# Gate and up with hi and lo of x as one 512-column operand, and the TensorE operands lowest in memory

### What is the reference?

```python
def swiglu(x, w_in, w_out):
    gate, up = jnp.split(x @ w_in, 2, axis=-1)
    return (jax.nn.silu(gate) * up) @ w_out

def first_block(...):                       # 2 layers
    x = layer_norm(DN_ALPHA * x + 0.5 * swiglu(x, ffn1_in[l], ffn1_out[l]), ...)
    x = layer_norm(DN_ALPHA * x + hybrid_mixer(x, ...), ...)
    x = layer_norm(DN_ALPHA * x + 0.5 * swiglu(x, ffn2_in[l], ffn2_out[l]), ...)

def second_block(...):                      # 2 layers
    x = x + merged @ w_o[l]                 # three mixers, gated
    x = x + (jax.nn.silu(gt) * up) @ w_ffn_out[l]
```

### What does the change do?

hi and lo of x lie side by side in one tile `xT`. For a piece of w_hi, one matmul moves all 512 columns (hi | lo) into a whole bank, and one of w_lo moves the 256 columns of hi into its first half. Gate and up have two banks each; per step ScalarE copies the second halves (gate, up) to SBUF and VectorE adds the first halves to them, ahead of tanh and the products. At the end of a feed-forward the last step's up, h, hi and lo are made in two halves of 128 positions, and one quarter of the step-9 down product is moved ahead of the last down product. `xT`, `w_hi`, `w_lo`, `hT`, `last` and the mixers' operands are allocated first, `w_raw` and `x` after them.

```diff
-        w_raw = sb("w_raw", [P, RING, CH])
+        xT = sb("xT", [P, KT, 2, SEQ], F32R)
+        xT_hi, xT_lo = xT[:, :, 0, :], xT[:, :, 1, :]
         w_hi = sb("w_hi", [P, RING + 1, CH], F32R)
         w_lo = sb("w_lo", [P, RING + 1, CH], F32R)
+        ...                                  # hT, last, oT, conv, pool ... now here
+        w_raw = sb("w_raw", [P, RING, CH])
         x = sb("x", [P, TT, DM])
-        xT_hi = sb("xT_hi", [P, KT, SEQ], F32R)
-        xT_lo = sb("xT_lo", [P, KT, SEQ], F32R)
...
-                                mm = three(pe, A[s][:, q * SEQ:(q + 1) * SEQ], w_hi[:, slot(ph, i + h), c:c + P],
-                                           w_lo[:, slot(ph, i + h), c:c + P], xT_hi[:, 4 * h + t, :],
-                                           xT_lo[:, 4 * h + t, :], h == 0 and q == 0 and t == 0, h == 1 and t == 3)
+                                pe.matmul(banks[:, q, :], w_hi[:, at, c:c + P], xT[:, kt, :, :].rearrange("p u c -> p (u c)"),
+                                          start=h == 0 and t == 0, stop=h == 1 and t == 3, skip_group_check=True)
+                                mm = pe.matmul(banks[:, q, 0:SEQ], w_lo[:, at, c:c + P], xT_hi[:, kt, :], start=False,
+                                               stop=h == 1 and t == 3, skip_group_check=True)
...
-            down(31, 0, False, False, hT_hi, hT_lo)
-            pe.wait_ge(hT_lo_done, f * FJ + FJ)
+            down(31, 0, both, False, False, hT_hi, hT_lo)
+            down(31, 1, (0,), False, False, hT_hi, hT_lo)
+            pe.wait_ge(hT_lo_done, f * HT_STEPS + FJ)
             pe.wait_ge(lo_done, chunk_no(g, 32) + RING)
-            down(32, 0, False, True, last_hi, last_lo, (acc_ready, acc_ready))
-            down(31, 1, False, False, hT_hi, hT_lo).then_inc(chunk_used, 1)
-            down(32, 1, False, True, last_hi, last_lo, (acc_ready, chunk_used))
+            down(32, 0, both, False, True, last_hi, last_lo, (acc_ready, acc_ready))
+            down(31, 1, (1,), False, False, hT_hi, hT_lo).then_inc(chunk_used, 1)
+            pe.wait_ge(hT_lo_done, f * HT_STEPS + (FJ + 1))
+            down(32, 1, both, False, True, last_hi, last_lo, (acc_ready, chunk_used))
...
+            def gate_low(k):
+                act.wait_ge(gu_ready, f * FJ + (k + 1))
+                act.wait_ge(t1_done, f * TH_STEPS + (k + 1))
+                act.activation(g_sb[:], gate_banks[:, :, SEQ:], ACT.Copy).then_inc(gl_copied, 1)
+            def up_low(k, used):
+                act.wait_ge(chunk_used, used)
+                act.wait_ge(h_ready, f * H_STEPS + (k + 1))
+                act.activation(u_sb[:], up_banks[:, :, SEQ:], ACT.Copy).then_inc(ul_copied, 1)
...
+            def gate(k):
+                dve.wait_ge(gl_copied, f * GATE_STEPS + k)
+                dve.tensor_tensor(g_sb[:], gate_banks[:, :, 0:SEQ], g_sb[:], ALU.add).then_inc(gate_summed, 1)
+                ...
+            def up(k, no, cols=slice(0, SEQ)):
+                dve.wait_ge(ul_copied, f * GATE_STEPS + k)
+                u = u_sb[:, :, cols]
+                dve.tensor_tensor(u, up_banks[:, :, 0:SEQ][:, :, cols], u, ALU.add).then_inc(up_summed, 1)
+                ...
...
             prefetch(0)
             if before_last is not None:
                 before_last()
-            step(FJ - 1, g, 30)
-            hT(FJ - 1, last_hi, last_lo)
+            gate(FJ - 1)
+            for tok in range(TT):
+                up(FJ - 1, FJ - 1 + tok, slice(tok * P, (tok + 1) * P))
+            for tok in range(TT):
+                c = slice(tok * P, (tok + 1) * P)
+                dve.wait_ge(hT_hi_done, f * HT_STEPS + (FJ + tok))
+                dve.tensor_tensor(last_lo[:, :, c], ...).then_inc(hT_lo_done, 1)
             prefetch(1)
```

More of the change, by code:

```diff
@@ L108, in bank @@
             return ctx.enter_context(nc.psum_tensor(name, [P, PANEL], F32))
-        A = [bank("bankA0"), bank("bankA1")]
+        gate_banks = ctx.enter_context(nc.psum_tensor("bankG", [P, 2, PANEL], F32))
+        up_banks = ctx.enter_context(nc.psum_tensor("bankU", [P, 2, PANEL], F32))
         O = [bank(f"bankO{i}") for i in range(4)]
-        T = [bank("bankT0"), bank("bankT1")]
-        w_raw = sb("w_raw", [P, RING, CH])
+        A = [gate_banks[:, 0, :], up_banks[:, 0, :]]
+        T = [gate_banks[:, 1, :], up_banks[:, 1, :]]
@@ L116, in build_program @@
+        xT = sb("xT", [P, KT, 2, SEQ], F32R)
+        xT_hi, xT_lo = xT[:, :, 0, :], xT[:, :, 1, :]
         w_hi = sb("w_hi", [P, RING + 1, CH], F32R)
         w_lo = sb("w_lo", [P, RING + 1, CH], F32R)
+        with ExitStack() as down:
+            hT_hi = sb("hT_hi", [P, 2, SEQ], F32R, scope=down)
+            hT_lo = sb("hT_lo", [P, 2, SEQ], F32R, scope=down)
+            last_hi = sb("last_hi", [P, 2, SEQ], F32R, scope=down)
+            last_lo = sb("last_lo", [P, 2, SEQ], F32R, scope=down)
@@ new lines, in build_program @@
+        oT_hi = {"B": sb("oT_hiB", [P, 4, SEQ], F32R)}
+        oT_lo = {"B": sb("oT_loB", [P, 4, SEQ], F32R)}
+        with ExitStack() as channels:
+            conv_hi = sb("conv_hi", [P, 2, SEQ], F32R, scope=channels)
+            conv_lo = sb("conv_lo", [P, 2, SEQ], F32R, scope=channels)
+            pool_hi = sb("pool_hi", [P, 2, SEQ], F32R, scope=channels)
+            pool_lo = sb("pool_lo", [P, 2, SEQ], F32R, scope=channels)
+            z_pad = sb("z_pad", [P, 2, 2 + SEQ], scope=channels)
+            run_b = sb("run_b", [P, 2, LAG + SEQ], scope=channels)
+            inv_count = sb("inv_count", [P, 2, SEQ], scope=channels)
+            conv_taps = sb("conv_taps", [P, 2, 3], scope=channels)
+            wf_raw = sb("wf_raw", [P, KT, HEADS], scope=channels)
+            wf = sb("wf", [P, KT, 2 * HEADS], F32R, scope=channels)
+            qk_gain = sb("qk_gain", [P, 2, HD], scope=channels)
+            forget = sb("forget", [P, 4, TT, HEADS], scope=channels)
@@ L118, in build_program @@
+        oT_hi["C"] = sb("oT_hiC", [P, 4, SEQ], F32R)
+        oT_lo["C"] = sb("oT_loC", [P, 4, SEQ], F32R)
+        with ExitStack() as early:
+            ka_T = sb("ka_T", [P, 4, SEQ], scope=early)
+            rope_tmp = sb("rope_tmp", [P, PANEL], scope=early)
+        oT_hi["A"] = sb("oT_hiA", [P, 4, SEQ], F32R)
+        oT_lo["A"] = sb("oT_loA", [P, 4, SEQ], F32R)
+        w_raw = sb("w_raw", [P, RING, CH])
         x = sb("x", [P, TT, DM])
-        xT_hi = sb("xT_hi", [P, KT, SEQ], F32R)
@@ L140, in build_program @@
             th_sb = sb("th_sb", [P, 512], scope=ff)
[L141 to L144, removed]
+            g_sb = sb("g_sb", [P, 2, SEQ], scope=ff)
+            u_sb = sb("u_sb", [P, 2, SEQ], scope=ff)
             pos_i = sb("pos_i", [P, TT], I32, scope=ff)
@@ L172, in build_program @@
             qb_T = sb("qb_T", [P, 4, SEQ], scope=mx)
[L173 to L197, removed]
         q2_T, k2_T = qi_T, qc_T
@@ L233, in build_program @@
         t1_done = sem("t1_done")
+        gl_copied = sem("gl_copied")
+        gate_summed = sem("gate_summed")
+        ul_copied = sem("ul_copied")
+        up_summed = sem("up_summed")
         h_ready = sem("h_ready")
@@ L444, in sp_ffn, with down @@
             load_out(g, 32, FJ - 1)
-        H_STEPS = FJ + 1
+        GATE_STEPS, UP_STEPS = FJ - 1, FJ
+        TH_STEPS, H_STEPS, HT_STEPS = FJ + 1, FJ + 2, FJ + 1
         def pe_ffn(pe, ph, src):
             g, f = G[ph], FFNS.index(ph)
-            def down(i, tok, first, last, hi, lo, done=None):
-                for n in range(2):
+            def down(i, tok, columns, first, last, hi, lo, done=None):
+                for n in columns:
                     mm = pe_part(pe, slot(ph, i), O[2 * tok + n], tok, 0, 2, first, last, hi, lo, col=n * PANEL, pitch=DM)
@@ L459, in down, with gate_up @@
                 return mm
-            def gate_up(gg, i, between=None):
+            def gate_up(gg, i, k, between=None):
                 for h in range(2):
@@ L465, in gate_up @@
                     pe.wait_ge(lo_done, chunk_no(gg, i + h) + RING)
-                    for s in range(2):
+                    for s, banks in enumerate((gate_banks, up_banks)):
+                        if h == 0:
+                            if s == 0:
+                                pe.wait_ge(gate_summed, f * GATE_STEPS + (k - 1))
+                            else:
+                                pe.wait_ge(up_summed, f * UP_STEPS + (k - 1))
                         for q in range(2):
@@ L469, in gate_up @@
                                 c = t * PANEL + s * 256 + q * P
-                                mm = three(pe, A[s][:, q * SEQ:(q + 1) * SEQ], w_hi[:, slot(ph, i + h), c:c + P],
-                                           w_lo[:, slot(ph, i + h), c:c + P], xT_hi[:, 4 * h + t, :],
-                                           xT_lo[:, 4 * h + t, :], h == 0 and q == 0 and t == 0, h == 1 and t == 3)
+                                at, kt = slot(ph, i + h), 4 * h + t
```

(116 more changed lines are left out.)

### What does the profiler show before the change?

How to read it: one execution, slowest core, us unless ns; L and a number is a source line. 1 busy time by engine, 2 the same in 40 slices (tenths; PEclk the granted TensorE clock), 3 DMA queues, 4 the chain that set the end, 5 groups by cost and what they waited for, 6 DMA issues and landing times.

```text
span 2119.4 us, 31387 instructions
## 1 busy us (share of the span) xinstructions
PE 2053.3 (97%) x12476; PEld 1818.6 (86%) x12476; DVE 1239.4 (58%) x1237; ACT 904.9 (43%) x1014; POOL 268.7 (13%) x209
## 2 busy tenths in 40 slices
PE   7998999999999999999999999899999999999999
PEld 6997778888998999778887998698889989888998
DVE  5555694566557555686466555565655565466554
ACT  3443355533443343345533433354444443544342
POOL 0000650010000000461010000412100012230000
PEclk9999999999999999999999999899999999999999
DMA  7555333355554555533455555344655553545553
GB/s 240 187 189 184 120 128 131 138 202 177 184 189 162 199 187 185 163 134 101 138 199 191 190 184 179 110 142 171 206 169 188 188 166 120 184 166 191 178 184 113
DMA packets 248901, 358.13 MB, mean 169 GB/s; under 512 B 24560, under 2 KB 164464, under 8 KB 248816
## 3 DMA queue, kind: packets, MB, share of 16 engines
q1 hardware_dynamic: 248816, 356.95, 50.2%
HBM read 355.85 MB, written 1.05 MB: 168 GB/s over the span
## 4 chain that ended last, share of the span: by engine, by line
PE 86%; DVE 8%; POOL 3%; ACT 2%; issue 1%; DMA 0%; SPq 0%; DVEq 0%; POOLq 0%; ACTq 0%
PE bankA L364 16%; PE bankA L366 15%; PE bankA L365 15%; PE bankO L364 11%; PE bankO L366 11%; PE bankO L365 11%; DVE w_lo L358 2%; PE bankO L817 1%; PE bankT L817 1%; ACT w_hi L348 1%; DVE x L657 1%; DVE x L654 1%; DVE stats L639 1%; POOL rope_tmp L1131 1%; DVE xT_lo L413 1%
## 5 line engine op out<-in xcount | busy, mean ns | idle before, releaser
L358 DVE TENSOR_TENSOR w_lo<-w_raw,w_hi 128x2048 fp32r<-128x2048 f32 (+1 forms) x330 | 765.5, 2328 | 488.0 <-ACT w_hi L348 488.0
L348 ACT ACTIVATE w_hi<-w_raw 128x2048 fp32r<-128x2048 f32 (+1 forms) x330 | 624.7, 1900 | 539.5 <-PE bankA L366 412.9
L364 PE MATMUL bankA<-xT_hi,w_hi 128*128 128x256 f32 x1984 | 562.0, 283 | 0.0
L366 PE MATMUL bankA<-xT_hi,w_lo 128*128 128x256 f32 x1984 | 561.1, 283 | 0.0
L365 PE MATMUL bankA<-xT_lo,w_hi 128*128 128x256 f32 x1984 | 561.0, 283 | 0.0
L364 PEld LDWEIGHTS bankA<-xT_hi,w_hi 128*128 128x128 f32 x1984 | 380.1, 192 | 3.4 <-issue 0.7
L365 PEld LDWEIGHTS bankA<-xT_lo,w_hi 128*128 128x128 f32 x1984 | 380.2, 192 | 2.8
L366 PEld LDWEIGHTS bankA<-xT_hi,w_lo 128*128 128x128 f32 x1984 | 380.2, 192 | 0.0
L364 PE MATMUL bankO<-w_hi,xT_hi 128*128 128x512 f32 x480 | 191.1, 398 | 10.6 <-DVE w_lo L358 5.2
L364 PE MATMUL bankO<-w_hi,hT_hi 128*128 128x512 f32 x480 | 189.8, 395 | 0.0
L365 PE MATMUL bankO<-w_lo,hT_hi 128*128 128x512 f32 x480 | 189.7, 395 | 0.0
(11 more groups left out here) (318 smaller groups left out, 2470.2 us busy)
## 6 DMA issues: line engine op xcount, KB each, us to landing
w_raw<-in_w_in_dram SPq DMA_DIRECT2D x184, 512.0 KB, 4.4
w_raw<-in_ffn_in_dram SPq DMA_DIRECT2D x176, 512.0 KB, 4.6
w_raw<-in_ffn_out_dram SPq DMA_DIRECT2D x88, 512.0 KB, 3.9
w_raw<-in_w_ffn_in_dram SPq DMA_DIRECT2D x88, 512.0 KB, 4.5
w_raw<-in_w_ffn_out_dram SPq DMA_DIRECT2D x44, 512.0 KB, 3.9
w_raw<-in_w_out_dram SPq DMA_DIRECT2D x16, 512.0 KB, 4.1
w_raw<-in_w_o_dram SPq DMA_DIRECT2D x16, 512.0 KB, 4.2
w_raw<-in_w_br_b_dram SPq DMA_DIRECT2D x8, 512.0 KB, 4.2
```

The lines of the kernel that those rows point to most:

```text
L348: act.activation(cut(w_hi, slot(ph, i), n), cut(w_raw, i % RING, n), ACT.Copy).then_inc(hi_done, 1)
L358: dve.tensor_tensor(cut(w_lo, slot(ph, i), n), cut(w_raw, i % RING, n), cut(w_hi, slot(ph, i), n).bitcast(F32), ALU.subtract).then_inc(lo_ ...
L364: pe.matmul(dst, hi, whi, start=start, stop=False, skip_group_check=True)
L366: return pe.matmul(dst, lo, whi, start=False, stop=stop, skip_group_check=True)
```

### What were the times without the change?

| | |
|---|---|
| time, median of 3 | 2117.51 us (2117.06 to 2118.08) |
| profiled execution, its own time | 2121.16 us |
| its span | 2119.4 us |
| TensorE matmul busy | 2053.3 us, 97% of the span |
| weight loads busy | 1818.6 us, 86% |
| VectorE busy | 1239.4 us, 58% |
| ScalarE busy | 904.9 us, 43% |
| chain that ended last | PE 86%, DVE 8%, POOL 3%, ACT 2% |
| matmuls 128x256 out of xT_hi, xT_lo | 3 x 1984, mean 283 ns each |
| granted TensorE clock, mean | 0.989 |

### Faster or slower?

Faster: a run takes 0.63% less time than it did.

| | before | after |
|---|---|---|
| time, median of 4 runs | 2117.28 us | 2104.56 us (2103.56 to 2105.43) |
| ratio, 95% interval | 1 | 0.9937 [0.9925, 0.9949] |
| span of the profiled execution | 2119.4 us | 2103.0 us |
| TensorE matmul busy | 2053.3 us | 2031.3 us |
| matmuls | 12476 | 10556 |

A forecast was written before the change was run, and what follows sets the result against it. TensorE was taken as the limit in the feed-forwards' transposed steps, priced by start-to-start distances. Merging -19 us, memory places nothing, feed-forward ends +7 us: about -12 us, so 2105 us, range 2088 to 2119.

The forecast's parts named there:

- TensorE bounds the loop, and distance from start to start is the price: Feed-forwards' ten transposed steps: TensorE busy 36 of 36 us; start-to-start distances count, not the modelled 283 ns.
- Two matmuls save 7 to 13 ns a group: Gate and up: pair at 347 to 353 ns against 360 for three matmuls; 13 to 25 us over 1920 groups.
- Moving operands in memory was given nothing: New allocation order of the operands: counted as no gain, since the profile rows could not separate its effect.
- Copies and sums are free inside the loop: Two copies and two sums per step, about 0.6 to 0.7 us each, fall into ScalarE and VectorE slack.
- At the ends they are not: Five feed-forward ends: sums, copies and halved operations put about 1.4 us before the norm on VectorE; 7 us back.
- The six down matmuls moved ahead: Feed-forward ends: tok 0's bank is finished six matmuls, 1.4 us, later; named beside the 7 us loss.
- the halved operations: Feed-forward ends: with sums and copies, they put about 1.4 us on VectorE in front of the norm's first sum.
- The way to the other side: Gate and up: 512 columns of x cost 240 ns or more, nothing saved, ends remain: 2125 us; slower given 0.12.

### Why the prediction came out right, with two terms wrong

The kernel was predicted at 2105 us and took 2104.56. The sum behind it was 19 us saved by merging, nothing for the new places in memory, and 7 us lost at the ends of the feed-forwards. The total came out by luck: merging saved 6 us less than that, and the places saved about as much as was missing.

Distances here are from the start of one matmul to the start of the next. hT is the stationary operand of the down product, last the same for the last step, oT that of the mixers' branch products.

- **Main cause.** The gain of 12.7 us has two sources of about equal net size. The new places in memory alone gave 7.2 us (the old kernel with them: ratio 0.9966); the merged operand together with its sums gave 5.9 us (the new kernel with the old places: 0.9972). Inside the second, the matmul pair saves 13 us by distances and the ends of the feed-forwards give 6 back.
- **TensorE bounds the loop, and distance from start to start is the price: right.** In the changed kernel it is busy for 36.00 of 36 us in the loop. The profile's mean of 283 ns a matmul would have promised some 330 us (three of 283 against one of 395 and one of 283, over 1920 groups).
- **Two matmuls save 7 to 13 ns a group, 19 us taken as the middle: the mechanism right, the size at the low end.** A group went from 359.7 to 352.9 ns, 13 us over 1920. The 13 ns bound came from mixer products of 227 ns; a 512-column matmul with x moving behaves like neither, 236 ns followed by 117 for the short one. With the merged matmul taken apart again the time was 2117.4 us, ratio 0.9999.
- **The Trainium skill's formula** ("TensorE: Matmul & The Clock Gate", "Back-to-back issue gap") is columns / 2.4 GHz + 2.5 ns for the gap of an isolated matmul. By it three matmuls would take 327.5 ns and the pair 325, an estimate of 5 us gained. The trace does not agree: 360 and 353 ns in this stream of fp32r matmuls that each load their weights.
- **Moving operands in memory was given nothing, as the rows could not separate it: wrong, and this is the step that failed.** The rows did hold a clue: 512-column matmuls were 233 ns apart with hT stationary and 227 with x's parts stationary, and the prediction used that difference as an uncertainty of the pair instead of asking what differed. It is the place of the stationary tile. With only hT, last and one branch's oT moved in the old kernel, hT fell from 233 to 227.5 ns, that branch's oT from 232.5 to 226.7, and the branches left where they were stayed at 232 to 233; the time fell to 0.9949 of before.
- **Copies and sums are free inside the loop: right** (36.00 of 36 us). **At the ends they are not: right, and the total near.** 7 us were predicted for five ends, 1.4 for each; 6.0 were measured in all, with three ends at 2.1 to 2.3, one at 0.7 and one 1.2 shorter, where the granted clock was higher than before. VectorE needs 8.2 instead of 6.2 us from its last lo split to the norm. With the last step done the old way the kernel took 2095.2 us, ratio 0.9903. Missed there: at one end TensorE idled 2.5 us and then worked at a granted clock of 0.51 for 3.3 us, which comes on top. In the whole profile it matters little: 52.8 us at the lower level, 50.7 before.
- **The six down matmuls moved ahead, and the halved operations, were counted among the causes of the longer ends: wrong.** The first half's bank was written in time (its products started at 658.24, when last_lo was done, the last of them ended at 661.25, and the norm began at 662.43). With whole pieces and the old order, sums kept, VectorE still needed 8.1 us and the ratio was 0.9940 against 0.9937. But TensorE then waited 2.88 us for last_lo, not 0.72, and the five ends took 4.8 us more by the traces. So the rearrangement takes back part of what the sums cost; the times cannot confirm how much.
- **The way to the other side** was 240 ns or more for 512 columns of x, so that nothing is saved. It came to 236, with a short matmul of 117 behind it instead of 120, so the pair stayed at 353.

### What carries over to other kernels?

Price a matmul stream by the distance between starts, per operand: where two groups of the same shape differ by a few ns, ask which operand and which place makes the difference before using the spread as a range. Merging moving operands saved 7 of 360 ns here for one matmul of three, and no columns, so what it gains goes with the number of matmuls removed, and the sums it needs are paid wherever their engine holds the chain, as at the end of a phase. There it pays to keep the old form for the last step: the kernel with that was faster than the change itself, 0.9903 against 0.9937.

### What did the runs show of the hardware?

- 512-column fp32r matmuls follow one another 5 to 6 ns later when their stationary 128x128 tile lies at certain places of the partition. By the sizes of the tiles, hT began about 130 KiB behind the first tile in the kernel before (233 ns) and 112 KiB behind it where it was moved (227.5 ns); x's parts at 96 to 112 KiB were at 227, and oT, at about 199 KiB or more, at 232.5. So the rows look like a step between the two and not like a slope. But the fast places also start at whole KiB and the slow ones do not (130.4 and 198.6 for the first of them, as many small tiles lie ahead), so depth and offset are not told apart, and why it is so is not shown.
- As a moving operand x did not care: 256 columns took 120 ns both behind 96 KiB and at the very front.
- The distance was not proportional to columns, nor columns plus a constant: 256 columns 120 ns alone, 512 columns 227 with weights moving, and 353 for the pair with x moving.
- Behind idle stretches of 2.5 and 2.9 us TensorE worked at a granted clock of 0.51 and 0.52 for over 3 us; behind others of 2.0 and 2.9 us it kept 1.00.
